# Row tiles of the attention taken from the last, which sees all keys, to the first

**Profiler page.** How to read it: one execution, slowest core, us unless ns; L and a number is a source line. 1 busy time by engine, 2 the same in 40 slices (tenths; PEclk the granted TensorE clock), 3 DMA queues, 4 the chain that set the end, 5 groups by cost and what they waited for, 6 DMA issues and landing times. The chain is left out here.

```text
span 3159.3 us, 36093 instructions
## 1 busy us (share of the span) xinstructions
PE 2960.0 (94%) x13209; PEld 1763.6 (56%) x13209; DVE 1399.6 (44%) x2480; ACT 451.4 (14%) x970; POOL 404.3 (13%) x567
## 2 busy tenths in 40 slices
PE   6899999999999969999999999999689999499998
PEld 5578888888644424444444444444445565255553
DVE  3141111111112123899999998655232231144553
ACT  2110000000011114400000110000222231122221
POOL 0000000000012110000000000066003200133332
PEclk9999999999999989899999999999899999699999
DMA  6322112211434242301202322266454412746642
GB/s 214 81 78 61 57 53 76 78 51 54 147 114 163 81 155 105 127 20 71 78 17 74 134 69 102 76 198 216 163 188 145 128 45 83 226 125 194 194 140 97
DMA packets 248895, 353.59 MB, mean 112 GB/s; under 512 B 42412, under 2 KB 164756, under 8 KB 243484
## 3 DMA queue, kind: packets, MB, share of 16 engines
q1 hardware_dynamic: 207436, 269.86, 26.4%
q0 software_dynamic: 14784, 61.88, 6.2%
q10 hardware_dynamic: 26544, 20.08, 2.2%
HBM read 267.86 MB, written 86.43 MB: 112 GB/s over the span
## 5 line engine op out<-in xcount | busy, mean ns | idle before, releaser
L276 PE MATMUL sbank<-w,xT 128*128 128x512 f32 x2048 | 884.0, 594 | 6.6 <-ACTq L227 2.9
L276 PEld LDWEIGHTS sbank<-w,xT 128*128 128x128 f32 x2048 | 389.5, 191 | 497.2 <-issue 490.2
L1062 PE MATMUL bank<-w,xT 128*128 128x512 f32 (+1 forms) x768 | 295.5, 540 | 0.0
L1126 PE MATMUL bank<-w,xT 128*128 128x256 f32 x1152 | 253.9, 380 | 0.0
L1126 PEld LDWEIGHTS bank<-w,xT 128*128 128x128 f32 x1152 | 217.8, 190 | 30.3
L1922 PE MATMUL at_bank_bc<-w,at_hT 128*128 128x512 f32 x512 | 230.0, 593 | 3.9 <-ACT at_bc_out L2080 3.9
L1062 PEld LDWEIGHTS bank<-w,xT 128*128 128x128 f32 x768 | 145.2, 193 | 124.3 <-issue 109.2
L1126 PE MATMUL bank<-w,area 128*128 128x256 f32 x960 | 212.1, 379 | 0.0
L894 DVE TENSOR_TENSOR pout<-pout,bank 128x256 f32<-128x256 f32 x120 | 50.5, 421 | 339.5 <-PE bank L1126 339.5
L1126 PEld LDWEIGHTS bank<-w,area 128*128 128x128 f32 x960 | 182.4, 190 | 24.8
L1568 DVE MATCH_REPLACE8 area<-m,area 128x384 f32<-128x384 f32 (+2 forms) x192 | 165.8, 877 | 0.0
(11 more groups left out here) (383 smaller groups left out, 3294.7 us busy)
## 6 DMA issues: line engine op xcount, KB each, us to landing
w<-in_w_in SPq DMA_DIRECT2D x18, 2048.0 KB, 10.2
w<-in_w_in SPq DMA_DIRECT2D x28, 1024.0 KB, 5.3
area<-in_x_prompt SPq DMA_DIRECT2D x16, 1024.0 KB, 7.5
proj<-pout_b SPq DMA_DIRECT2D x64, 256.0 KB
proj<-pout SPq DMA_DIRECT2D x96, 128.0 KB, 1.7
headT<-area ACTq DMA_DIRECT2D x8, 1024.0 KB, 9.4
area<-roped_q_of_decode POOLq DMA_DIRECT2D x32, 256.0 KB
w<-in_w_out SPq DMA_DIRECT2D x4, 2048.0 KB, 15.7
```

The source lines that it names most:

```text
L276: last = k.nc.tensor.matmul(bank[0:r, 0:self.w], k.xT[:, c, r0:r0 + r], k.w[:, u, c, 0:self.w], start=c == 0, stop=c == KT - 1)
L1062: last = nc.tensor.matmul(dst[:, 0:wd], k.xT[:, c, t * P:(t + 1) * P], wc, start=c == 0, stop=c == KT - 1)
L1126: last = nc.tensor.matmul(bank[t][:, 0:256], x(c, t), at[name][:, c, :], start=first and c == 0, stop=c == 7, skip_group_check=True)
```

**Starting point.**

| | us |
|---|---|
| median of 3 runs (3156.34 to 3163.57) | 3161.3 |
| profiled execution, its own time | 3160.96 |
| its span | 3159.3 |
| PE busy (share of span) | 2960.0 (94%) |
| DVE busy | 1399.6 (44%) |
| ACT busy | 451.4 (14%) |
| product with w_out in the attention (L1922), 512 matmuls in 32 groups | 230.0 |

**Reference program.**

```python
# group B: selected keys, causal
valid = pos[None, :] <= (s0 + jnp.arange(qb))[:, None]
idx, ok = select_keys(qi_b, wi_b, ki, valid, n_sel)
s = jnp.einsum('bqhd,bqnhd->bqhn', q, ks) * (SA_DH ** -0.5)
s = jnp.where(ok[:, :, None, :], s, -jnp.inf)
o = jnp.einsum('bqhn,bqnhd->bqhd', jax.nn.softmax(s, axis=-1), vs)
out = o * jax.nn.silu(sa_z)
# group C: memory tokens
a = jax.nn.softmax(jnp.einsum('blhd,bmhd->bhlm', q, mk) * (MEM_DH ** -0.5), axis=-1)
out = jnp.einsum('bhlm,bmhd->blhd', a, mv) * jax.nn.silu(mem_z)
# end of the layer
y = x + rmsnorm(concat(A, B, C) @ w_out, g_post)
```

**Change tried.** The row tiles are taken in the order 7, 6, ..., 0 and not 0, 1, ..., 7: unit s works on row tile 7 - s // 4. Loads, the bias width and the stores of the partial y follow. VectorE copies the part of the turned weights beyond 512 keys for wide units only; these are now units 0 to 15 and not 16 to 31, so that the count of such copies that others wait for, `wide(n)`, changes with it. The pipeline, the lags and the slots of `decode` stay.

```diff
+        def row_tile(t):
+            return QT - 1 - t
+
         def width(s):
-            return (s // H + 1) * P
+            return (row_tile(s // H) + 1) * P
 
         def wide(n):
-            return max(0, n - 4 * H)
+            return min(n, 4 * H)
...
             def load(t):
-                rows, u = slice(t * P, (t + 1) * P), t % 2
+                r, u = row_tile(t), t % 2
+                rows = slice(r * P, (r + 1) * P)
...
-                sp.dma_start(bias[:, u, 0:(t + 1) * P], k.sel[rows, 0:(t + 1) * P]).then_inc(loaded[u], 16)
+                sp.dma_start(bias[:, u, 0:(r + 1) * P], k.sel[rows, 0:(r + 1) * P]).then_inc(loaded[u], 16)
...
-                    sp.dma_start(k.y_part[n // O_B * P:(n // O_B + 1) * P, n % O_B * O_W:(n % O_B + 1) * O_W],
-                                 out[:, n % 2, :]).then_inc(y_out[n % 2], 16)
+                    r = row_tile(n // O_B)
+                    sp.dma_start(k.y_part[r * P:(r + 1) * P, n % O_B * O_W:(n % O_B + 1) * O_W], out[:, n % 2, :]).then_inc(y_out[n % 2], 16)
...
-            sp.dma_start(k.y_part[SEQ - P:SEQ, D - O_W:D], out[:, n % 2, :]).then_inc(y_out[n % 2], 16)
+            sp.dma_start(k.y_part[0:P, D - O_W:D], out[:, n % 2, :]).then_inc(y_out[n % 2], 16)
...
             def keep(s):
                 if width(s) > 512:
                     dve.wait_ge(p_turned, s + 1)
-                    dve.wait_ge(mixed, s)
+                    if s:
+                        dve.wait_ge(mixed, s)
```

**Effect.** New time over old: 1.0042, so close to no change.

The changed kernel takes 3171.3 us (median of 7 runs, 3167.97 to 3181.6), the kernel before 3161.3 us (7 runs, 3154.76 to 3166.11). The ratio is 1.0042, with a 95% interval of 1.0025 to 1.0059: slower by 0.4%. The profiled execution has a span of 3168.6 us, 9.3 more than before.

A forecast was written before the change was run, and what follows sets the result against it. The prediction took six opening slots, unfilled by the w_out product, as decisive: 23 us more there, about 17 less in filled slots, net +6; +6 for the clock, taken in part: +10, so 3171 us, range 3163 to 3178.

The forecast's parts named there:

- The slot of a wide unit without a product: Six opening slots without the w_out product: 8.9 us per 1024-key slot, about 8.2 per 896-key; 52 us, 23 more than before.
- The clock: Opening slots: if the clock falls as often as before, some 22 us run at half speed, adding 6 us.
- first sum: Attention slots: net +6 us at full clock, and +6 us for half speed in the opening, before taking a part.
- The work that leaves the filled slots: Slots with the w_out product: wide units leave and narrow ones enter, 31.4 less 14.8, about 17 us saved.
- The damping: Last step of the forecast: only a part of the clock's +6 us is taken, giving +10 us in all.
- What was said to be free: Loads: 0.8 MB more bias falls into 12 us of idle queues, w_out load hidden either way; no gain there.
- The other side: Opening: full clock throughout and better copy overlap remove its present 13 us loss, about 3159 us; same 0.22, faster 0.04.
- The present loss of the old opening: Six opening slots before the change: 13 us lost, which would go if the wide opening kept the full clock.

**Why the prediction was right.**

**Main cause.** The change puts units of 1024 and 896 keys into the six opening slots of the attention, which have no product with w_out to fill their waits, and moves units of 128 and 256 keys to slots that have one. The opening grows by 30.8 us (28.9 to 59.7) and the other slots shrink by 18.2, so the slots take 12.6 us more. Two experiments show it. With the tiles of 128 and 256 keys put back first and only the other six tiles falling, the slots took 383.5 us (383.3 before) and the kernel 3159.01 us, 0.9999 of before. With 41.2 us of unused matmuls in the opening of both orders, the two kernels' slots lasted 407.20 and 407.66 us, and their times were 3188.47 and 3189.41 us.

**The sign and the size.** Forecast were 3171 us and slower; measured were 3171.3 against 3161.3 us, and by the ratio's interval 8 to 19 us more. The profiled execution shows 12.6 us in the slots, less 2.9 us by which untouched earlier stages happened to be shorter. That the medians agree to 0.3 us is in part luck: the terms below were off by 1 to 2 us each, the earlier stages by 2.9, and the errors nearly cancel.

**The slot of a wide unit without a product.** The prediction read the chain from a filled slot: dots, bias, maximum, exponential, the copies of the turned result (hT) and of the turned memory weights (pmT) on ScalarE, the product of the memory weights with the memory values (mix_m), the turn of the exponentials p; 8.9 us at full clock, 8.2 for 896 keys, six slots 52 us. Measured were 10.0 to 10.4 us and 9.5, together 59.7. Up to the end of the exponential it was right, 6.9 us against 6.7, and 17.0 of the 18.3 us of idle time are mix_m waiting for pmT. In one such slot the memory weights were turned by 2343.0 us and copied at 2345.47, behind the exponential and the hT copy, although ScalarE stood idle until 2344.06: the kernel's order for ScalarE has the copy last. The Trainium skill, page "PSUM — Partial Sum Buffer", section "Engine vs sequencer instructions", says that ScalarE's queue is strictly first in, first out. The trace agrees.

**A second wait that the prediction left out.** mix_m waits for VectorE as well, which finishes the unit before only after the maximum of 1024 keys. In the same slot that result was there at 2344.49 us and mix_m began at 2345.90, so only about 1.3 of its 2.90 us of waiting hung on the late copy. With that copy moved ahead of the exponential the slots took 389.7 us, 6.2 of the 12.6 us less, and mix_m still waited 8.3 us in six slots. How the other half divides between the rest of the chain and the low clock was not measured.

**The clock.** The prediction's first sum had 6 us for half speed, as if the low clock were spread over the opening. It falls in a pattern: behind the waits, 2.55 to 3.10 us long, mix_m and the turn of p run at 0.50 to 0.52 in five of the six slots (0.61 over the sixth, and over the dots behind it), and the long dots and mix that follow run near 1.0. In a slot of 1024 keys mix_m took 1.0 and the turn of p 1.7 us to the start of what follows, and not 0.4 and 0.9. By these rows an estimate of the low clock's cost is 7.7 us in the opening and 0.9 in the next slot; 59.7 less 7.7 is the 52 us that the chain gave. The granted clock in the opening was 0.84; the prediction had taken the old opening's 0.79. So the place of the low clock and its size were off, 7.7 us against 6.

**The work that leaves the filled slots.** Forecast 17 us, measured 18.2. A product was taken as 7.2 us from its busy time; to the start of what follows it is 3.43 + 3.44 = 6.9. A slot of 128 keys with a product lasted 8.74 us in the changed kernel (2629.16 to 2637.90 us), so 1.9 us of its own and not 2.3, and one of 1024 keys 12.56 - 6.87 = 5.7 and not 5.4. In the kernels with unused matmuls the other slots shrink by 19.2 us; without them it is 1 less, mostly the low clock behind the wide opening. The opening grew by 1.8 us more than forecast and the other slots shrank by 1.2 more, and these two misses nearly cancel: 30.8 - 18.2 = 12.6 against the forecast 29 - 17 = 12.

**The damping.** From a sum of 12 the prediction took 10: it counted 4 of the 6 us for the clock, and no row spoke for that. For the slots the full sum was the better number.

**What was said to be free.** The bias loads, larger by 0.8 MB, cost nothing: the wait before the first dots is 1.77 us in both traces, and it is for VectorE. The load of w_out is hidden in both: no wait of TensorE for it shows. In the slots behind the last unit there is one wait of 0.23 us more: a product waits for the copy of its PSUM bank, because the turn of one block of 128 keys, and not of eight, stands between two products there.

**The other side.** The way to no loss was a full clock throughout the opening together with copies that overlap better. The full clock did not come; by the estimate above it would have given back 8.6 us (7.7 and 0.9), and the slots would still have taken some 4 us more than before. The present loss of the old opening, put at 13 us, was 17.3 us by what the unused matmuls filled. It had its own low clock, so against it the low clock adds little: of the 12.6 us, 9.4 are more idle time and 3.2 are slower matmuls.

**What to carry to other kernels.**

In a software pipeline whose first slots lack the filler of the later ones, put the units with the shortest chains there. Cost an order by slots: length of the unfilled slot minus what the same unit costs in a filled slot; here some 10 us against 5.7 (12.56 - 6.87) for a unit of 1024 keys, 9.5 against 5.1 (12.01 - 6.87) for 896, and 4.8 (28.9 / 6) against 1.9 to 2.4 for a narrow one. By this rule the six wide slots lose 27 us and the six narrow ones 17, which gives 10 of the 12.6 us. The total of work, which is the same in both orders, does not show it. Where a slot is bound by latency, look at in-order queues for a short copy that stands behind a long exponential, and then at what else its reader waits for: that one move gave back 6 of 12.6 us.

**What the runs showed that was not expected.**

Unused matmuls of 41.2 us put into the wide opening made the slots only 11.7 us longer: 29 us of them vanish in 18.3 us of waits and about 11 us of low clock. In the narrow opening of the old order the low clock was worth nearly as much, 8 us beside 9.2 us of waits, so the old opening of 28.9 us held only 11.5 us of attention work at full clock (52.7 - 41.2).

The wait that the profile names need not be the one that holds. With the memory weights copied before the exponential, mix_m was put down to a copy that had ended 0.9 us before it, and VectorE's result ended 0.1 us before it.
